# Router logits with the routing weights stationary in four column groups

## The edit

The routing weights become the stationary operand, padded from 20 to 32 columns. Residual slice `k` is the moving operand, and its product goes to column group `k % 4` (PSUM partitions 32(k % 4) and up), so that slices 0 to 3 and 4 to 6 are summed in two blocks, after projection slices 5 and 7. ScalarE copies the four groups to SBUF between its third and fourth square. Per token chunk, one product with a 0/1 matrix (`fold`, 128 by 20) sums the four groups and turns them to token rows, and slice 7 is added by a product of the old form. The zeroing product goes, the padding columns are cleared once, the gains are multiplied into 32 columns in place of 20.

```diff
--- before.py
+++ after.py
@@ -32,7 +32,7 @@
                     ("rotate", ROT), ("own_causal", TSA), ("own_neg", TSA * TSA // (GRP * TS)),
                     ("ahead", 16), ("spread", TSA), ("before", P), ("limits", 4),
                     ("expert_tri", 256), ("expert_slot", 16), ("extra_slot", 16), ("extra_items", 10),
-                    ("first_items", 16), ("holds", 11), ("lanes", P), ("halves", 2), ("marks", 36)):
+                    ("first_items", 16), ("holds", 11), ("lanes", P), ("halves", 2), ("marks", 36), ("fold", 20)):
         out[name] = slice(at, at + n)
         at += n
     return out, at
@@ -74,6 +74,7 @@
     BLK = NPAGE * P // MOBA_BLOCK
     EP = 4
     R5 = EP + NE
+    RW = 32
     NR = NT * R5 // EP
     LH = NH + KV
     TG = GRP * TS
@@ -148,7 +149,7 @@
         shared = sb("shared", [P, 1536])
         probT = sb("probT", [P, 2, 2 * P])
         wsS = sb("wsS", [TSA, 4, TSA])
-        w_route = sb("w_route", [P, DEPTH, KT, R5])
+        w_route = sb("w_route", [P, DEPTH, KT, RW])
         b_all = sb("b_all", [P, DEPTH, R5])
         gains_in_rows = sb("gains_in_rows", [P, DEPTH, 2, 4])
         gains_rows = sb("gains_rows", [P, DEPTH, 8])
@@ -265,12 +266,15 @@
         expert_slot = cst[:, cols["expert_slot"]]
         extra_slot = cst[:, cols["extra_slot"]]
         halves = cst[:, cols["halves"]]
+        fold = cst[:, cols["fold"]]
+        part_logits = std[:, 1, :]
+        LOGIT_AT = 320
 
 
         names = """dispatch h_out ident_in x_row xr_t xr_sb x_in w_v_in const_in small_in gains_in pages_in w_u_in w_out_in
             fill prep prep_sb xt squared meansq rooted normed
             z z_sb vtok vtok_sb mixed gated proj res chunk_out
-            logits rinv marked shifted exped picked counted hrows hrows_sb yt dve_step
+            logits part_lg part_lg_sb rinv marked shifted exped picked counted hrows hrows_sb yt dve_step
             xrows_sb hrows_t
             qkv qkv_sb hsq hms hroot hrec hnormed rot rcos rsin roped kvt kvt_sb rows_out
             ps pneg pexp pnorm pt pt_sb po po_sb
@@ -544,6 +548,8 @@
             pool.tensor_copy(marks[:, :, :, 0:6], cst[:, cols["marks"]].rearrange("p (c k n) -> p c k n", c=NT, k=2)).then_inc(S["fill"], 1)
             pool.tensor_copy(items[:, 0:NE], cst[0:1, cols["first_items"]]).then_inc(S["fill"], 1)
             pool.tensor_copy(holds[:, :], cst[0:1, cols["holds"]]).then_inc(S["fill"], 1)
+            for l in range(DEPTH):
+                pool.memset(w_route[:, l, :, R5:RW], 0.0).then_inc(S["fill"], 1)
 
             def experts(l):
 
@@ -676,6 +682,9 @@
                 ready_for(ACT.Sqrt)
                 for i, (c, half, bank) in enumerate(ROW_ORDER):
                     n = tok[c][1]
+                    if i == NT:
+                        act.wait_ge(S["part_lg"], l + 1)
+                        act.copy(part_logits, PS[:, 7, 0:T]).then_inc(S["part_lg_sb"], 1)
                     act.wait_ge(S["hrows"], 2 * NT * l + i + 1)
                     act.activation(row_squares[0:n, i, :], PS[0:n, bank, :], ACT.Square,
                                    accum_out=t_sums[half][0:n, c:c + 1]).then_inc(S["squared"], 2 if i in (3, 4) else 1)
@@ -910,7 +919,7 @@
                 dve.wait_ge(S["rinv"], 2 * l + 2)
                 lg5 = lg[:, :, :].rearrange("p (c r) n -> p c (r n)", c=NT)
                 for c, (_, m) in enumerate(tok):
-                    last = dve.scalar_tensor_tensor(out=lg5[0:m, c, :], in0=PS[0:m, 7, c * 32:c * 32 + R5], scalar=t_rec[0:m, c:c + 1],
+                    last = dve.scalar_tensor_tensor(out=lg5[0:m, c, :], in0=PS[0:m, 7, LOGIT_AT + c * 32:LOGIT_AT + c * 32 + R5], scalar=t_rec[0:m, c:c + 1],
                                                     in1=b_all[0:m, l, :], op0=ALU.mult, op1=ALU.add)
                 link(last)
                 ranks(link, lg[:, :, :], NR)
@@ -1138,7 +1147,8 @@
                     dve.tensor_copy(bs_all[:, j - 4, :], PS[:, 6, 0:T]).then_inc(S["prep_sb"], 1)
             dve.wait_ge(S["small_in"], SMALL)
             folded = w_route[:, :, :, :].rearrange("p l k n -> p (l k) n")
-            dve.tensor_tensor(folded, folded, gains[:, 2 * KT:4 * KT].unsqueeze(2).to_broadcast([P, DEPTH * KT, R5]),
+            dve.wait_ge(S["fill"], 14 + DEPTH)
+            dve.tensor_tensor(folded, folded, gains[:, 2 * KT:4 * KT].unsqueeze(2).to_broadcast([P, DEPTH * KT, RW]),
                               ALU.mult).then_inc(S["prep_sb"], 1)
             dve.tensor_copy(gains_rows[:, :, :].rearrange("p l (j h) -> p l j h", h=2),
                             gains_in_rows[:, :, :, :].rearrange("p l h j -> p l j h")).then_inc(S["prep_sb"], 1)
@@ -1356,17 +1366,32 @@
 
                 l = first // KT
 
-                def stats(k):
-                    pe.wait_ge(S["res"], first + k + 1)
+                def part_of_logits(ks):
+
+
+                    pe.wait_ge(S["res"], first + ks[-1] + 1)
+                    for k in ks:
+                        g = k % 4
+                        mm = pe.matmul(PS[g * RW:(g + 1) * RW, 7, 0:T], w_route[:, l, k, :], xT[:, k, :],
+                                       start=(k < 4), stop=(k >= 4 or k == 3))
+                    if ks[-1] == KT - 2:
+                        mm.then_inc(S["part_lg"], 1)
+
+                def all_logits():
+
+
+                    pe.wait_ge(S["part_lg_sb"], l + 1)
+                    pe.wait_ge(S["res"], first + KT)
                     for c, (at, m) in enumerate(tok):
-                        mm = pe.matmul(PS[0:m, 7, c * 32:c * 32 + R5], xT[:, k, at:at + m], w_route[:, l, k, :], start=False, stop=(k == KT - 1),
-                                       skip_group_check=True)
-                    if k == KT - 1:
-                        mm.then_inc(S["logits"], 1)
+                        out = PS[0:m, 7, LOGIT_AT + c * 32:LOGIT_AT + c * 32 + R5]
+                        pe.matmul(out, part_logits[:, at:at + m], fold, start=True, stop=False)
+                        mm = pe.matmul(out, xT[:, KT - 1, at:at + m], w_route[:, l, KT - 1, 0:R5], start=False, stop=True)
+                    mm.then_inc(S["logits"], 1)
 
                 def row_half(i):
                     c, half, bank = ROW_ORDER[i]
                     at, m = tok[c]
+                    pe.wait_ge(S["res"], first + half * 4 + 4)
                     for j in range(4):
                         mm = pe.transpose(PS[0:m, bank, j * P:(j + 1) * P], xT[:, half * 4 + j, at:at + m], ident)
                     mm.then_inc(S["hrows"], 1)
@@ -1375,16 +1400,16 @@
                     if ob >= 3:
                         pe.wait_ge(S["res"], first + ob - 2)
                     tiles(4 + ob % 3, *weights(ob), src, S["proj"], ready if ob == 0 else None)
-                    if ob == 0:
-                        pe.matmul(PS[:, 7, 0:NT * 32], ones[0:1, :], zero[0:1, :].to_broadcast([1, NT * 32]), start=True, stop=True)
-                    if ob >= 1:
-                        stats(ob - 1)
+                    if ob == 5:
+                        part_of_logits(range(4))
+                    if ob == KT - 1:
+                        part_of_logits(range(4, KT - 1))
                     if 4 <= ob < KT - 1:
                         row_half(ob - 4)
                 pe.wait_ge(S["res"], first + KT)
                 for i in range(NT, 2 * NT):
                     row_half(i)
-                stats(KT - 1)
+                all_logits()
 
             def route(l):
 
@@ -1860,6 +1885,7 @@
     nt = TP // P + 1
     half = (row[:, 0] >= SLOT).astype(np.float32)
     c[:, cols["halves"]] = np.stack([2 * P * nt + half, 4 * P * nt + half], 1)
+    c[:, cols["fold"]] = row % 32 == np.arange(20)[None, :]
     marks = np.zeros((P, nt, 2, 6), np.float32)
     left = nt - np.arange(nt)[None, :, None]
     marks[..., 0] = 2 * row[:, :, None]
```

## What the kernel has to compute

```python
x = rms_norm(h, norm2[i]).reshape(B * T, D)
g_prob = jax.nn.softmax(x @ w_group + b_group, axis=-1)          # 4 groups
g_w, g_idx = lax.top_k(g_prob, 1)
e_logits = (x @ w_router + b_router).reshape(-1, 4, 4)           # 16 experts
e_logits = jnp.take_along_axis(e_logits, take, axis=1)[:, 0]     # those of the chosen group
e_prob = jax.nn.softmax(e_logits, axis=-1)
e_w, e_idx = lax.top_k(e_prob, 2)
...
y = sum over the two chosen experts of w_down @ (silu(w_gate x) * w_up x)
```

## Baseline

| what | value |
|---|---|
| time, median of 3 runs (lowest to highest) | 708.53 us (707.66 to 708.75) |
| profiled execution, its span | 708.8 us |
| TensorE busy | 623.1 us, 88% |
| VectorE / ScalarE / GpSimd busy | 39% / 20% / 17% |
| projection of layer 0, 117.5 to 151 us: TensorE busy, clock, share of the DMA engines | 32.12 of 33.50 us, 1.00, 0.09 |
| projection of layer 1, 514 to 541 us: the same | 24.94 of 27.00 us, 1.00, 0.26 |
| routing of layer 0, 150 to 170 us: the same | 15.35 of 20.00 us, 0.76, 0.92 |
| router logit matmuls | 96 passes in both layers, median 236 ns, matmul busy times overlap |

### One profiled run, no edit

One profiled execution on the slowest core, in us unless ns is written; L12 is line 12 of the kernel. 1 busy time (PEld: TensorE's weight loads), 2 busy tenths in 40 slices (PEclk: granted clock), 3 DMA queues, 4 the chain that ended last, 5 costly groups with the idle time before them and its releaser, 6 DMA issues. The chain is left out here.

```text
span 708.8 us, 11288 instructions
## 1 busy us (share of the span) xinstructions
PE 623.1 (88%) x4109; PEld 417.8 (59%) x4109; DVE 274.0 (39%) x829; ACT 142.8 (20%) x320; POOL 117.0 (17%) x173
## 2 busy tenths in 40 slices
PE   3999999978999988699999997985997899998860
PEld 1777777854655644476666675564784465554420
DVE  2221231044444332535675776340004454433224
ACT  4012001052111111222111554221005211111100
POOL 0000000001222321004322321230000123232210
PEclk9999899988999998789999999898898999999985
DMA  9885004067799994699423666589916779999635
GB/s 342 275 355 227 11 0 186 1 240 262 298 412 409 410 410 190 238 387 359 150 77 118 220 222 221 192 295 389 412 81 243 278 270 411 412 409 413 240 147 201
DMA packets 60820, 184.58 MB, mean 260 GB/s; under 512 B 12142, under 2 KB 12832, under 8 KB 56542
## 3 DMA queue, kind: packets, MB, share of 16 engines
q1 hardware_dynamic: 49022, 153.16, 56.6%
q0 software_dynamic: 10400, 26.00, 10.2%
q10 hardware_dynamic: 1344, 4.72, 1.7%
HBM read 178.44 MB, written 13.50 MB: 271 GB/s over the span
## 5 line engine op out<-in xcount | busy, mean ns | idle before, releaser
L1352 PE MATMUL PS<-hT,half_b 128*128 128x288 f32 x384 | 104.8, 429 | 3.7 <-DMA half_b<-in_b_w_o 3.7
L1352 PEld LDWEIGHTS PS<-hT,half_b 128*128 128x128 f32 x384 | 75.2, 201 | 26.8 <-issue 4.9
L557 POOL DMA_INDIRECT zT<-h_rows,where x33 | 34.1, 1034 | 254.4 <-DVE where L995 241.1
L1352 PE MATMUL PS<-hT,half_a 128*128 128x288 f32 x256 | 68.6, 423 | 0.0
L1463 PE MATMUL PS<-ew_in,zT 128*64 128x256 f32 x480 | 57.9, 396 | 2.5 <-DMA ew_in<-in_moe_w_up 1.8
L562 POOL DMA_INDIRECT y_rows<-zT,where x33 | 33.4, 1013 | 158.5 <-ACT zT L730 153.5
L1352 PEld LDWEIGHTS PS<-hT,half_a 128*128 128x128 f32 x256 | 48.7, 195 | 17.7 <-DVE zT L1198 2.8
L1053 DVE COPY zT<-PS 128x128 f32<-128x128 f32 x33 | 9.6, 291 | 111.3 <-PE PS L1474 105.7
L1463 PEld LDWEIGHTS PS<-ew_in,zT 128*64 128x64 f32 x480 | 37.9, 143 | 24.5 <-issue 9.5
L730 ACT COPY zT<-PS 128x512 f32<-128x512 f32 x33 | 19.3, 586 | 101.2 <-PE PS L1485 101.2
L983 DVE TENSOR_SCALAR zT<-lanes,slots 128x128 bf16<-128x128 bf16 (+1 forms) x222 | 38.9, 247 | 1.8 <-DVE slots L1086 1.3
(11 more groups left out here) (310 smaller groups left out, 900.3 us busy)
## 6 DMA issues: line engine op xcount, KB each, us to landing
ew_in<-in_moe_w_gate SPq DMA_DIRECT2D x15, 1024.0 KB, 16.1
ew_in<-in_moe_w_up SPq DMA_DIRECT2D x15, 1024.0 KB, 18.4
ew_down<-in_moe_w_down SPq DMA_DIRECT2D x15, 1024.0 KB, 15.9
half_b<-in_moe_w_gate SPq DMA_DIRECT2D x6, 1024.0 KB, 12.9
half_b<-in_moe_w_up SPq DMA_DIRECT2D x6, 1024.0 KB, 15.6
half_b<-in_moe_w_down SPq DMA_DIRECT2D x6, 1024.0 KB, 12.3
half_a<-in_moe_w_gate SPq DMA_DIRECT2D x6, 1024.0 KB, 11.7
half_a<-in_moe_w_up SPq DMA_DIRECT2D x6, 1024.0 KB, 12.7
```

The lines of the kernel that those rows point to most:

```text
L557: pool.indirect_dma_start(out=x_slots[:, u, :], out_offset=None, in_=h_dram.rearrange("t (h n) -> (t h) n", h=2), in_offset=bass.IndirectO ...
L1352: mm = pe.matmul(PS[:, bank, 0:T], w[:, k, col:col + P], src[:, k, :], start=(k == 0), stop=(k == KT - 1))
```

## A guess before measuring

The matmul queue was taken to bound both projections: 4.0 us out and about 0.55 in gives 3.45 us a layer, about 3.25 after a 0.2 us late copy, 6.5 for two, hence 702.0 us, range 700.3 to 705.0.

## On the chip

Faster: a run takes 1.2% less time than it did.

The kernel with the change took 700.75 us, the median of four runs (693.82 to 701.75), against 708.64 us for the kernel before on the same chip. The ratio is 0.9884 with a 95% interval of 0.9842 to 0.9926, which is 5.2 to 11.2 us less. The profiled execution took 700.85 us, its span is 699.1 us. The forecast was 702.0 us with a range of 700.3 to 705.0.

What follows compares the result with a forecast made beforehand.

Steps and rivals of the forecast that it cites:

- The projections are bound by TensorE: Both output projections: TensorE runs without a gap, so the matmul queue bounds them; 3.45 us a layer net ahead of last tile.
- Four column groups overlap: Turned logit products: four column groups overlap as in attention, where a 512-column pass holds the queue for 0.11 us.
- Each logit step costs 0.61 us: Inside a projection: each of seven logit steps holds the matmul queue 0.61 us; six lie before the last tile.
- the zeroing product: Ahead of a projection's logit steps: 0.46 us in the records, of which the forecast counts 0.38 as saved.
- A block of eight overlapped passes costs 0.55 us: Projection: eight turned passes of 288 columns hold the queue about 0.55 us, one block before the last tile, one behind.
- The tail grows by about 0.2 us: Behind the last projection tile: ScalarE's new copy, about 0.4 us, fits mostly before the first square, perhaps 0.2 us late.
- the doubled final logits: After the last tile: six passes become twelve, some 0.6 us more, hidden because VectorE waits for ScalarE's root.
- the forecast 3.45: Each layer ahead of the last projection tile: net gain of 3.45 us, 4.0 taken out against about 0.55 put in.
- the forecast 3.25: Each layer's projection with its tail: about 3.25 us gained, 6.5 us for two layers.
- The expert stages move with the projections: Expert stages: their weight transfers are released by the same tiles, so they should move with the projections; no separate size.
- the strongest rival: Second projection's wait for weights: layer 0's lead is lost, time stays at 707.5 to 708.6 us; no chance stated.
- The forecast of slower: Expert stages held by unmoved transfers, copy and fold each add 0.5 us to both tails: 710.5 us, chance 0.03.

## Looking back

### Why the prediction was right, and which terms were off

The main cause: the matmul queue, which bounds both output projections, holds 3.95 us less work in each layer ahead of the last tile. From the first residual add of a projection to the last it was 33.13 us with the logits made in the old way and 29.18 with the change, in both layers and to 0.01 us in every profile that has the one form or the other; with the tail 0.07 us longer that is 2 x 3.88 = 7.8 us. The medians fell by 7.9 us, from 708.64 to 700.75 (95% interval 5.2 to 11.2); that the two agree to 0.1 us is luck, as the two profiles differ by 9.7 us, of which 7.8 lie in the projections and their tails and the rest in other stages. Changed in layer 0 alone the kernel took 703.75 us, in layer 1 alone 703.70, beside 708.97 before; with only the padding, clearing and constants of the change, and the logits made in the old way, it took 709.07.

- *The projections are bound by TensorE, so matmuls taken out of them shorten the kernel.* Right, as the layer-by-layer runs show: the layer that has the change is short, the other is not, and each alone gives a gain to the end.
- *Four column groups overlap.* Right, and it was read from another stage of the profile, attention. Eight passes over 288 columns hold the queue for 0.62 us in four groups and for 2.06 us in one. With all turned products in one group the kernel took 706.06 us, and a layer's projection and tail were 2.3 us longer than with four; so 2.3 us of a layer's 3.88 us are the overlap, and the other 1.6 came without it, from turning the products and gathering them in two blocks. The Trainium skill, TensorEngine Tiling (Array Packing), section Performance Considerations, names this form for a moving side of 32 columns: swap the two operands and use four column tiles. It states up to four times the speed in theory (section Overview); by the trace it is 3.3 times here.
- *Each logit step costs 0.61 us, read as the start of the next tile less the start of the step.* Too small. Between two adds a step cost 0.72 us, or 0.63 to 0.67 beside a row turn. The next tile starts 0.61 us after the step, but its 16 passes then take 3.99 us to the next step (122.75 - 118.76) where a tile that follows another or a row turn takes 3.88 (133.06 to 136.94): the return to the tile costs 0.11 us that the start does not show. Six steps were worth 4.13 us and not 3.66, and the zeroing product 0.59 and not 0.38.
- *A block of eight overlapped passes costs 0.55 us.* It holds the queue for 0.62 us and moves the next add by 0.77. The forecast's own rate, 0.11 us for a pass of 512 columns in attention, gives 8 x 0.11 x 288/512 = 0.49 us; why it said 0.55 it did not work out. The 0.15 us between 0.62 and 0.77 are there with all products in one column group too (2.06 and 2.21), so they belong to entering and leaving the block, not to the overlap: 0.10 us on the way in, as the block starts 3.98 us after its tile (128.30 to 132.28) where a row turn starts 3.88 us after its own (133.39 to 137.27), and 0.05 on the way out. The Trainium skill, TensorEngine Tiling (Array Packing), section Key Properties, says that a change of the tiling mode drains TensorE. The trace agrees as far as an idle 0.39 us of the weight loads ahead of each block goes; but the row turn at 137.27, whose record shows the same 128*32 form, follows its tile without that idle time. No run here took the change of mode away by itself, so the cause of the 0.15 us stays open.
- *The tail grows by about 0.2 us, and the doubled final logits are hidden.* The tail grew by 0.07 us, and not through the new work in it: with the preparation alone and the logits made in the old way it was already 3.87 us, for 3.81 before and 3.88 after. In that kernel and in the one after, the last row turns wait once more for the residual, a wait that the change adds, and start 0.60 and 0.61 us after the last add, for 0.51 before; no run took that wait out, so it is the likely cause and not a shown one. ScalarE's copy (142.43 to 142.83) ended before the square at 143.12 could begin, and the final logits ended 0.73 us ahead of VectorE's use of the root, so both are hidden.
- The sum: 4.72 us a layer taken out and 0.77 put in, where 4.0 and 0.55 were forecast, which made 3.95 us of the forecast 3.45. Most of both misses is time at the switches that a reading from the next start alone leaves out; the larger one was on the side of the gain. With the tail, a layer gave 3.88 us for the forecast 3.25, and two layers 1.26 us more, which is what the forecast of 702.0 us lay above the measured 700.75.
- *The expert stages move with the projections.* Right. From layer 0's root to the first product of the second projection it was 345.6 us before, 344.4 after and 345.1 to 346.9 in the four kernels that had parts of the change. The wait for that projection's weights did grow (idle 3.72 us before, 6.71 after, 3.30 to 6.15 in the others), which made losing layer 0's gain there the strongest rival; but the whole stretch did not grow with it: with layer 0 alone changed the wait was 4.84 us, the stretch 345.6 us as before, and the kernel took 703.75 us.

The forecast of slower, 710.5 us because transfers hold the expert stage and the tails grow, did not happen: the first expert weights of layer 0 were issued at 141.79 us, at the same moment as the last residual add, where they had gone out at 147.07.

### What to carry to other kernels

Price a small group of matmuls between two streams by the period of the stream with and without it, at its consumer, not by the start of the next instruction: here the second reading left out 0.11 of the 0.72 us of a logit step, 0.15 of the 0.77 us of the block and 0.21 of the 0.59 us of the zeroing product. A product with few output columns in a queue that bounds its stage is worth turning, with the few columns stationary in separate column groups, if the fold and turn behind it can hide under another wait, as they did here; the overlap alone was more than half of the gain. Judge such a change by the length of the stage, which repeated to 0.01 us, as the whole time varied by several us.

### What the runs showed that was not expected

- The weight loads of the eight passes of the first block were busy for 1.59 us with all products in one column group and for 0.16 us with four groups, as this line of the timeline of the kernel after shows (PEld is TensorE's weight loads):

```profile
132.27 0.16 PEld L1375 LDWEIGHTS PS<-xT,w_route 128*32 128x32 f32 x8 [0.39 <-issue]
```

- The untouched stages vary by more than half of the gain: from layer 1's root to the end the profiles of the six kernels have 166.0 to 171.7 us, and 29 runs of the kernel before range from 704.72 to 712.56 us. One of the four runs of the changed kernel took 693.82 us, the other three 700.66 to 701.75.
- In the profile after, attention ended 9.0 us earlier than before (its last row turns start at 482.66 for 491.69 us), but the second projection started only 6.5 us earlier (490.03 for 496.53), since its weights had not landed. The timeline of the kernel before, TensorE, and then that of the kernel after:

```profile
496.53 6.64 PE L1352 MATMUL PS<-hT,half_b 128*128 128x288 f32 x16 [3.72 <-DMA half_b<-in_b_w_o]
```

```profile
490.03 15.30 PE L1362 MATMUL PS<-hT,half_b 128*128 128x288 f32 x51 [6.71 <-DMA half_b<-in_b_w_o]
```

From layer 0's root to these row turns it was 340.8 us before and 337.0 after, 3.8 us less in stages that the change leaves alone, and the wait took 2.5 us of that back. A gain that is made in attention might meet the same wait; no run here tests it.
